# HGRN levels: masked products put into the sum by predicated copies from PSUM

**Trace summary.** How to read it: one execution, slowest core, us unless ns; L and a number is a source line. 1 busy time by engine, 2 the same in 40 slices (tenths; PEclk the granted TensorE clock), 3 DMA queues, 4 the chain that set the end, 5 groups by cost and what they waited for, 6 DMA issues and landing times. The chain is left out here.

```text
span 2648.4 us, 46518 instructions
## 1 busy us (share of the span) xinstructions
PE 2350.9 (89%) x19032; PEld 2246.2 (85%) x19032; DVE 1730.3 (65%) x2750; ACT 1105.7 (42%) x1870; POOL 1683.9 (64%) x721
## 2 busy tenths in 40 slices
PE   6958734799999999999977967579999999999998
PEld 5938634799999999999977943379999999999998
DVE  4854275279567727888868355626956782788887
ACT  4501112345555444444434531334555544444443
POOL 5703012668766688888865843566876668888885
PEclk9968966899999999999998987789999999999999
DMA  4400010345444455555543533234544445555553
GB/s 157 153 32 1 5 64 5 136 139 183 158 144 144 145 178 181 183 182 179 182 134 112 183 142 131 74 138 141 180 163 145 144 144 174 181 180 183 181 179 127
DMA packets 101651, 369.69 MB, mean 140 GB/s; under 512 B 15328, under 2 KB 15680, under 8 KB 98112
## 3 DMA queue, kind: packets, MB, share of 16 engines
q1 hardware_dynamic: 101440, 366.71, 41.0%
HBM read 352.08 MB, written 14.58 MB: 138 GB/s over the span
## 5 line engine op out<-in xcount | busy, mean ns | idle before, releaser
L263 POOL TENSOR_TENSOR weights_halves<-weights_raw,weights_halves 128x1024 fp32r<-128x1024 f32 x638 | 1541.4, 2419 | 541.6 <-ACT weights_halves L255 541.3
L255 ACT CAST weights_halves<-weights_raw 128x1024 fp32r<-128x1024 f32 x638 | 669.5, 1051 | 940.3 <-PE peer L284 487.1
L768 DVE TENSOR_TENSOR gated<-acts,gated 128x264 fp32r<-128x264 f32 x256 | 615.2, 2404 | 127.6 <-ACT gated L658 127.6
L284 PE MATMUL peer<-ffn_in_hi,weights_halves 128*128 128x264 f32 x4608 | 646.5, 288 | 19.5 <-PEq L151 19.5
L284 PEld LDWEIGHTS peer<-ffn_in_hi,weights_halves 128*128 128x128 f32 x4608 | 589.7, 189 | 23.6 <-issue 23.6
L272 PE MATMUL peer<-gated,weights_halves 128*128 128x264 f32 x2048 | 583.2, 285 | 0.0
L270 PE MATMUL peer<-gated,weights_halves 128*128 128x264 f32 x2048 | 581.2, 284 | 0.0
L271 PE MATMUL peer<-gated,weights_halves 128*128 128x264 f32 x2048 | 579.8, 283 | 0.0
L271 PEld LDWEIGHTS peer<-gated,weights_halves 128*128 128x128 f32 x2048 | 385.8, 188 | 0.0
L270 PEld LDWEIGHTS peer<-gated,weights_halves 128*128 128x128 f32 x2048 | 385.4, 188 | 0.0
L272 PEld LDWEIGHTS peer<-gated,weights_halves 128*128 128x128 f32 x2048 | 384.3, 188 | 0.0
(11 more groups left out here) (455 smaller groups left out, 2483.7 us busy)
## 6 DMA issues: line engine op xcount, KB each, us to landing
weights_raw<-in_up SPq DMA_DIRECT2D x256, 512.0 KB, 3.5
weights_raw<-in_down SPq DMA_DIRECT2D x256, 512.0 KB, 3.5
weights_raw<-in_ssm_w_in SPq DMA_DIRECT2D x40, 512.0 KB, 3.5
weights_raw<-in_w_q SPq DMA_DIRECT2D x32, 512.0 KB, 3.5
weights_raw<-in_ab_w_in SPq DMA_DIRECT2D x30, 512.0 KB, 3.5
weights_raw<-in_ssm_w_out SPq DMA_DIRECT2D x16, 512.0 KB, 3.5
states<-in_ssm_in SPq DMA_DIRECT2D x8, 1024.0 KB, 4.9
ssm_sample<-states SPq DMA_DIRECT2D x8, 1024.0 KB, 3.9
```

The lines of the kernel that those rows point to most:

```text
L255: act.copy(self.halves[:, 0, slot, :], self.raw[:, slot, :]).then_inc(self.hi_made, 1)
L263: pool.tensor_tensor(self.halves[:, 1, slot, :], self.raw[:, slot, :], self.halves[:, 0, slot, :].bitcast(F32), ALU.subtract).then_inc(sel ...
L284: ins = pe.matmul(out, self.halves[:, half, n % RING, at], both[side], start=start and half == 0 and side == 0 and k == 0, stop=stop and h ...
L768: core.gated_lo.inc(dve.tensor_tensor(a_lo[:, j % RING, :], acts[:, j, :], a_hi[:, j % RING, :].bitcast(F32), ALU.subtract))
```

**Starting point.**

- median of three runs: 2670.3 us
- the three runs: 2670.3, 2650.86, 2671.84 us
- profiled execution, its time: 2650.25 us
- profiled execution, its span: 2648.4 us
- mean granted TensorE clock: 0.934
- busy TensorE matmul: 2350.9 us (89%)
- busy VectorE: 1730.3 us (65%)
- busy ScalarE: 1105.7 us (42%)
- busy GpSimd: 1683.9 us (64%)

**Reference program.**

```python
gcum = jnp.cumsum(gc, axis=1)
rel = masked_decay(gcum[:, :, None] - gcum[:, None, :], mask)
att = jnp.einsum('bthk,btshk->btsh', qc, rel * kc[:, None])
o = (jnp.einsum('btsh,bshv->bthv', att, vc)
     + jnp.einsum('bthk,bhkv->bthv', qc * jnp.exp(gcum), s))
```

**Change tried.**

`masked` and GpSimd's adds are taken out. VectorE writes the diagonal into `att` as before; for each level it then copies the PSUM banks into `att` where the mask of that level is not zero (the mask's bits read as whole numbers), and leaves the other elements as they are. A cover waits for the cover before it, and no longer for GpSimd. The number of VectorE instructions stays the same.

```diff
-            masked = core.sb(local, "masked", [P, 2, HALVES, HGRN_TILES, P])
...
-            masked0, added0 = core.part_multiplied.at, core.pool_done.at
+            masked0 = core.part_multiplied.at
...
-                    def cover(level, to, which):
+                    def cover(level):
                         slot = (level + 1) % 2
                         dve.wait_ge(core.pe_done.sem, mult0 + level + 2)
-                        if level >= 2:
-                            dve.wait_ge(core.pool_done.sem, added0 + level - 1)
+                        if level >= 0:
+                            dve.wait_ge(core.part_multiplied.sem, masked0 + level + 1)
                         for half in range(HALVES):
-                            last = dve.tensor_tensor(to[:, half], banks[2 * slot + half][:, :].rearrange(
-                                "p (a j) -> p a j", a=4), which.broadcast_to((P, 4, P)), ALU.mult)
+                            got = banks[2 * slot + half][:, :].rearrange("p (a j) -> p a j", a=4)
+                            if level < 0:
+                                last = dve.tensor_tensor(att[:, half], got, core.ident.unsqueeze(1).broadcast_to((P, 4, P)),
+                                                         ALU.mult)
+                            else:
+                                which = mask[:, MASK_LEVEL + level:MASK_LEVEL + level + 1, :].bitcast(U32)
+                                last = dve.copy_predicated(att[:, half], which.broadcast_to((P, 4, P)), got)
                         core.part_multiplied.inc(last)
...
-                @block.gpsimd
-                def _(pool):
-                    for level in range(LEVELS):
-                        pool.wait_ge(core.part_multiplied.sem, masked0 + level + 2)
-                        if level:
-                            pool.wait_ge(core.pool_done.sem, added0 + level)
-                        core.pool_done.inc(pool.tensor_tensor(att, att, masked[:, level % 2], ALU.add))
```

More of the change, by code:

```diff
@@ L1465, in scale @@
                             e[:, :, w:2 * w], ALU.mult))
-                    def cover(level, to, which):
+                    def cover(level):
                         slot = (level + 1) % 2
                         dve.wait_ge(core.pe_done.sem, mult0 + level + 2)
-                        if level >= 2:
-                            dve.wait_ge(core.pool_done.sem, added0 + level - 1)
+                        if level >= 0:
+                            dve.wait_ge(core.part_multiplied.sem, masked0 + level + 1)
                         for half in range(HALVES):
-                            last = dve.tensor_tensor(to[:, half], banks[2 * slot + half][:, :].rearrange(
-                                "p (a j) -> p a j", a=4), which.broadcast_to((P, 4, P)), ALU.mult)
+                            got = banks[2 * slot + half][:, :].rearrange("p (a j) -> p a j", a=4)
[5 more added lines that the diff above has]
+                                last = dve.copy_predicated(att[:, half], which.broadcast_to((P, 4, P)), got)
                         core.part_multiplied.inc(last)
                     gaps(0)
-                    cover(-1, att, core.ident.unsqueeze(1))
+                    cover(-1)
                     gaps(1)
@@ L1484, in _ @@
                         if level:
-                            cover(level - 1, masked[:, (level - 1) % 2],
-                                  mask[:, MASK_LEVEL + level - 1:MASK_LEVEL + level, :])
-                    cover(LEVELS - 1, masked[:, (LEVELS - 1) % 2], mask[:, MASK_LEVEL + LEVELS - 1:MASK_LEVEL + LEVELS, :])
+                            cover(level - 1)
+                    cover(LEVELS - 1)
                 @block.scalar
```

**After the run.** The edit saved 0.65% of the run time.

| | before | after |
|---|---|---|
| median of 20 runs | 2672.07 us | 2657.76 us |
| range of the runs | 2650.72 to 2674.22 us | 2636.93 to 2660.2 us |
| the stage, first gap to the copy behind the loop | 46.66 us | 32.60 us |
| mean granted TensorE clock, first to last cover | 0.72 | 0.89 |

The ratio of the times is 0.9935, with a 95% interval from 0.9917 to 0.9953: the kernel is faster by 0.65 per cent, or by 0.54 per cent if the medians are compared. The medians differ by 14.3 us, and the stage alone by 14.06 us. The runs of both kernels lie in two groups some 20 us apart, with 18 and 2 of the 20 runs before and 14 and 6 after, so that the ratio is moved a little by the shares of the groups; inside the upper group the medians differ by 13.3 us, inside the lower one by 12.0.

A forecast was written before the change was run, and what follows sets the result against it. The prediction took VectorE, held up by GpSimd's adds, to bound HGRN's level loop. Stalls of 10.8 us and some 2.5 us at the end, with copies at no extra cost, gave about 13 us off 2670.3: 2657 us, between 2636 and 2667.

The forecast's parts named there:

- Stalls of VectorE: HGRN's level loop: each GpSimd add costs a VectorE product into `right` 2.15 us; five stalls, about 10.8 us, go.
- The last addition: End of HGRN's level loop: GpSimd's last add, 2.34 us, ends the stage; with its handover some 2.5 us go.
- Predicated copies at the price of the products: Level loop: fourteen predicated copies replace fourteen products, taken at the same time, 1.28 us for two.
- Three times the price, the way to a slower kernel: Predicated copies take three times as long as products: 18 us more, 2675 us; slower by over 1% given 0.03.
- two ways open: Level loop: TensorE at its lower clock could bind, leaving some 6 us gain, or a high clock gives up to 15.
- The sum of about 13 us: Level loop: 10.8 us of stalls and some 2.5 us at the end go; copies, buffer and waits add nothing.
- the way to 15 us: Level loop: if the denser work keeps TensorE's clock high, up to 15 us go.
- the serial stages that follow: Behind HGRN's level loop: stages follow one after the other, so the stage's gain should reach the end undiminished.
- forecast to stay within 1%: Whole kernel: within 1% given 0.77, faster by over 1% 0.2, slower by over 1% 0.03.

**Why the prediction was right.**

The main cause of the measured outcome: GpSimd's additions held up VectorE, and the change removes them. In five of the seven levels an addition of 128x1024, reading two tensors from SBUF, ran for 2.72 us, and the VectorE product into `right` (both inputs in SBUF) that began beside it took 2.83 us in place of 0.68. These stalls lay on the path and are 10.75 of the 14.06 us by which the stage, HGRN's level loop, became shorter. With additions of other data put back into the changed kernel, and nothing waiting for them, the products took 2.83 to 2.85 us again, the stage 44.38 us in place of 32.60, and the whole kernel 2671.2 us against 2672.07 before. With memsets of 2.66 us in the same places the stage stayed at 32.62 us. Of the rest of the 14.06 us, 2.40 us are the last addition, behind which the stage ended, and 1.16 us less waiting of VectorE for TensorE, from which some 0.4 us go off for the copies that replace the masked products.

The Trainium skill (SBUF — State Buffer, section Who interferes with whom) says that a VectorE instruction with two SBUF inputs contends with a GpSimd instruction that reads SBUF, and not with one that only writes it. By that rule the additions hold VectorE and the memsets do not, and the runs agree: 2.83 us beside an addition, 0.68 beside a memset.

Point by point:

- **Stalls of VectorE, 10.8 us forecast.** The seven products into `right` were busy 15.5 us before and 4.8 us after the change, 10.7 less.
- **The last addition, 2.5 us forecast.** Nothing on VectorE was slowed by it, but the stage could not end before it. The time from the last cover (VectorE's masking of a level's products) to the end of the stage went from 4.05 to 1.65 us: 2.40.
- **Predicated copies at the price of the products.** Two took 1.32 to 1.35 us, against 1.27 to 1.29 us for two products. The extra was put at zero and is about 0.06 us of VectorE's time for each level, 0.4 us in all. With the additions left out and the masked products kept (`att` then holds only the diagonal) the stage took 32.48 us, against 32.60 with the copies, so only 0.12 us of it reached the stage. Three times the price, the way to a slower kernel, is excluded.
- **TensorE.** The prediction left two ways open: TensorE at its lower clock binds and only 6 us are left, or the denser work keeps the clock high and up to 15 us go. The second came. Between the first and the last cover the granted clock was 0.72 before and 0.89 after, and the last sixteen matmuls took 2.03 us in place of 3.76. VectorE waited 3.23 us for TensorE ahead of its last cover before, and 0.91 and 1.16 us ahead of two covers after: 1.16 us less. The sum of about 13 us had no term for this; the prediction named a higher clock only as the way to 15 us, and this wait, less the price of the copies, is most of what the sum was short of the 14.06 us. Inside the loop that makes 10.75 + 1.16 - 0.36 (six levels with copies, 0.06 each) = 11.55 us, against 11.65 measured.
- **The whole time.** 2657 us was forecast from 13 us off, and the median is 2657.76 us. That it came within 1 us is partly luck: the median before, 2670.3 us of three runs, is 2672.07 us of twenty, 1.8 us more, and the gain was 14.3 us, 1.3 more than forecast; the two nearly cancel. The stage lost 14.06 us, and the medians differ by 14.3: nothing behind the stage gave the time back, as was argued from the serial stages that follow. From the end of the stage to the end of the profiled span it was 2226.7 us before and 2228.5 after, and 2227.4 to 2229.3 in the three kernels of the experiments, a scatter that does not go with the length of the stage. The change was forecast to stay within 1%, and it is 0.65% by the ratio, 0.9935 (0.9917 to 0.9953).

**What to carry to other kernels.**

When a VectorE instruction takes four times as long in some places as in others, on the same shape (here 2.83 us and 0.68), look for what runs on GpSimd in just those places; here the short duration was its price. Work "given" to GpSimd was not free here: beside a VectorE product of two SBUF inputs each addition of 2.72 us cost VectorE 2.15 us. Where the masks of a sum do not overlap, a predicated copy from PSUM does the masking and the summing in one instruction, here at nearly the price of the masked product (two took 1.32 to 1.35 us against 1.27 to 1.29).

**What the runs showed of the hardware that was not expected.**

The additions seem to have cost twice: beside the stalls themselves, TensorE's clock was lower where they ran. In the kernel before, TensorE stood idle 3.03 us in wait for `right`; the granted clock was still 1.00 (2.4 GHz) when its matmuls began again at 396.93 us and was 0.50 (1.2 GHz) some 0.3 us later, so that these sixteen took 3.58 us. After the change TensorE waits less than a microsecond for `right` from the third level on, the clock stays at 1.00 there, and sixteen matmuls take 2.03 to 2.05 us. In the changed kernel with additions put back, a wait of 2.46 us was followed by sixteen matmuls of 3.48 us, and the mean granted clock from the first to the last cover was 0.66, against 0.89 without additions and 0.89 with memsets. This is one profile of each kernel, and which part of the pauses brings the clock down is not shown. The rows are from the kernel before:

```profile
396.93 3.58 PE L1507 MATMUL level<-right,left 128*128 128x128 f32 x16 [3.03 <-DVE right L1463]
```

```profile
396.80:397.00 0.20, 0.07 (x1) 0.07 (x1) 0.17 (x2) 0.00 (x0) 0.00 (x0) 1.00 0.00 0
```

```profile
397.20:397.40 0.20, 0.20 (x3) 0.20 (x3) 0.20 (x1) 0.00 (x0) 0.00 (x0) 0.50 0.00 0
```

And additions were longer beside VectorE too: one that began beside a VectorE product took 2.72 us, one that met none 2.34 us.

The trace of the kernel before also shows that the inputs of the VectorE product count, in the channel mixer far behind this stage. There GpSimd makes low halves of weights by subtractions of 128x1024 from SBUF. A VectorE product of 128x264 with one input in PSUM (`peer`), which began 0.23 us after the start of such a subtraction, took 0.43 us; a VectorE subtraction of the same shape with both inputs in SBUF, which began 0.27 us after the start of one, took 2.42 us (start, duration, engine, line, operation):

```profile
985.84 2.41 POOL L263 TENSOR_TENSOR weights_halves<-weights_raw,weights_halves 128x1024 fp32r<-128x1024 f32 x1 [0.49 <-ACT weights_halves L255]
986.07 0.43 DVE L756 TENSOR_TENSOR acts<-peer,acts 128x264 f32<-128x264 f32 x1 [2.47 <-ACT peer L694]
...
1038.22 2.40 POOL L263 TENSOR_TENSOR weights_halves<-weights_raw,weights_halves 128x1024 fp32r<-128x1024 f32 x1 [0.48 <-ACT weights_halves L255]
1038.49 2.42 DVE L768 TENSOR_TENSOR gated<-acts,gated 128x264 fp32r<-128x264 f32 x1 [0.47 <-ACT gated L658]
```

Of the 256 such subtractions on VectorE the shortest took 0.42 us and the median 2.42. Whether these are on the path of the whole kernel no run here shows.
